# Who copies the turned probabilities out of PSUM, and three blocks of a decoder step made one

## The chip, the cores and the metric

One Trainium2 chip, all eight cores. Every core runs the same program on its own share of the data; the cores do not talk to each other. The time is that of the slowest core, in device microseconds (us). A core has TensorE (PE in the profile: matmuls and transposes into PSUM), VectorE (DVE), ScalarE (ACT), GpSimd (POOL) and SyncE (SP, which here only issues DMAs). Each engine works its own queue in the order in which the instructions were written and waits on semaphores where the code says so.

## What is computed

One layer of a hybrid decoder: RMS norm, a combined input projection, three groups of heads (latent attention, trailing mean pooling, a Conformer convolution), gates, an output projection, a second norm, and the residual. Cut to what matters here:

```python
h = rms_norm(x, p['norm_pre'])
z = h @ p['w_in']
c_q, c_kv, k_r, u_pool, u_conv, gate = jnp.split(z, SPLIT_AT, axis=-1)
...
s = mla_scores(qa_b, qr_b, ckv, krope)
s = jnp.where(pos[None, :] <= qp_b[:, None], s, -jnp.inf)
p = jax.nn.softmax(s, axis=-1).astype(ckv.dtype)
return jnp.einsum('bhqk,bkr->bqhr', p, ckv)
...
o_att = jnp.einsum('blhr,rhd->blhd', o_lat, p['w_uv']).reshape(B, L, ATT_W)
mixed = jnp.concatenate([o_att, y_pool, y_conv], axis=-1) * jax.nn.silu(gate)
out = rms_norm(mixed @ p['w_out'], p['norm_post'])
return (x + out, ...)
```

A prompt has 2048 tokens and 1024 channels; beside it 8 samples of 4 new tokens each attend to 2048 cached ones.

## The kernel before

Numbers are held as two float32r halves, high and low: a "split" is a ScalarE copy (high) and a VectorE subtraction (low), and a product is three matmuls (`PASSES`).

**Stage 1** (`stage1`) computes the latent keys of all 17 token tiles on every core. A list `steps` sets the order on every engine; tile p has its X step at p, its copy of z and its squares two and three steps later, and groups of four tiles ("quads") go through E1 to E6: mean and power, rotary keys on GpSimd, three scaled copies of the keys on ScalarE (`three_keys`, E4, line 505), the turn on TensorE (`turn_latents`, E5, lines 434 and 438), and the split of what was turned (E6). After the last tile the step OWN makes the core's own query products and splits three weight slabs (slabs 2, 3 and 4) in one go; POOL and CONV are two more products of the core's own rows. SP's queue loads 1.4 MB of query weights (`load_query_weights`) ahead of slabs 4 and 5. The stage is an `nc.Block` of its own, so all engines meet when it ends.

**Stage 1b** (`stage1b`) is a second program in a second block. The list `extras` orders the remaining input products (q, c, p, g), the query path (n, u, a), the samples' attention (d...) and the first four score units (s); VectorE and ScalarE take its results in the order `taking`, each from one of eight PSUM banks. A small reduction (`same`) stands at VectorE's start.

**Stage 2** (`stage2`, same block) is the prompt's attention: eight items (strip of 64 queries times group of four heads), each of two pairs. Per item i: T turns the first two banks of probabilities, S computes the scores of a later pair, R turns the denominators, V(i, 0) and V(i, 1) alternate between `values` of one bank and `turn` of the bank two further on. A bank of turned probabilities (128x512, in one of two PSUM banks, `TB`) is copied to `probT` in SBUF by `take`: even banks by ScalarE (line 1385), odd ones by VectorE (line 1437). On ScalarE stand, in the same queue, the exponentials of the pair that comes next (`exps`, line 697, one per 512 keys; up to four of them per pair); they are written after the first two banks of a V step. `scores` of a pair whose PSUM bank is still to be read waits for the exponential four units back, and T waits for all exponentials of its item. In VectorE's queue stand the maxima (line 683), their negatives (line 692) and the taps of the convolution (line 710). Small products (`filler_at`: PL, MEAN, VAR, VROWS, PW) are hung behind certain V steps.

**Stage 3** (`stage3`) is a third block: all engines meet, then the heads' values are expanded (line 1578, all eight heads), gated (line 1635), split (lines 1610 and 1631), and the output product runs over eight slabs of `w_out` (line 1589, 192 matmuls), then the second norm, the residual `xres` and the stores.

Of the kernel before, what the change touches and what calls it, by code (L numbers as in the profile page):

```python
# [26 lines left out]
P = 128  # L27
D_MODEL = 1024
# [88 lines left out]
def stage1(nc, a, k):  # L117

    ctx = ExitStack()
    with ctx:  # L120
# [3 lines left out]
        def sem(name):  # L124
            return ctx.enter_context(nc.semaphore("s1_" + name))
# [59 lines left out]
        WARM_START, WARM_TILE = 16, 6  # L185

# [27 lines left out]

        DEEP = 9
# [18 lines left out]
        with nc.Block() as block:  # L234
            @block.sync
            def _(sp):
                def load_x(p):
                    if p >= 5:

                        sp.wait_ge(s["x_lo"], before(p) + 1)  # L240
                    sp.dma_start(xr_of(p), a["xT"][p - 1, :, :, :]).then_inc(x_ld[place_of(p)], 16)

                def load_slab(n):
                    sp.dma_start(ring[:, n % SLOTS, :, :], a["slabs"][n, :, :, :]).then_inc(k["slab_ld"][n % SLOTS], 16)

                def load_own(part):
                    two = slice(2 * part, 2 * part + 2)
                    sp.dma_start(xo[:, two, :], a["xo"][:, two, :]).then_inc(xo_ld[part], 16)

                def load_query_weights():  # L250

                    sp.wait_ge(s["xo_sum"], KC - 1)
                    w_uq, w_ukT, _, sin_q = query_weights(k)
                    for dst, src in ((w_uq, "w_uq"), (w_ukT, "w_ukT"), (sin_q, "sin_q")):
                        sp.dma_start(dst, a[src]).then_inc(k["uq_ld"], 16)

                def store_latents(q):
                    sp.wait_ge(s["lat"], upto(q))
                    sp.wait_ge(s["kr3"], q + 1)
                    if q == 0:  # L260
                        sp.dma_start(a["ckv_s"], lat[0:DEC, TILES, :]).then_inc(s["outs"], 16)
                        sp.dma_start(a["krope_s"], kr3[0:DEC, 0, 0:ROPE]).then_inc(s["outs"], 16)
                        return
                    r = slice((q - 1) * BANK, q * BANK)
                    sp.dma_start(a["ckv_p"][r, :].rearrange("(j p) n -> p j n", p=P), lat[:, 4 * q - 4:4 * q, :]).then_inc(s["outs"], 16)
                    sp.dma_start(a["krope_p"][r, :].rearrange("(j p) n -> p j n", p=P), kr3[:, :, 0:ROPE]).then_inc(s["outs"], 16)

                for part, loaded in enumerate(wkv_ld):
                    blocks = slice(part * KC // 4, (part + 1) * KC // 4)
                    sp.dma_start(wkv_raw[:, blocks, :], a["w_kv"][:, blocks, :]).then_inc(loaded, 16)  # L270
                    if part == 1:
                        load_x(1)
                load_x(2)
                load_x(3)
                sp.dma_start(ident[:, :], a["ident"]).then_inc(s["idt"], 16)
                for step, n in steps:
                    if step == "X" and n <= PLACES:
                        for p in range(5 if n else 4, PLACES):
                            if n == max(before(p), 0):
                                load_x(p)  # L280
                        if n == 0:
                            sp.dma_start(g_kv[:, :], a["kv_norm"].broadcast_to([P, KV_RANK])).then_inc(s["consts"], 16)
                            sp.dma_start(cst[:, :, :], a["cs_tok"]).then_inc(s["consts"], 16)
# [1579 lines left out]
```

## Time and profile before

| | us |
|---|---|
| median of 3 runs | 304.78 (303.58 to 304.94) |
| the profiled execution | 302.94 |
| its span, first to last instruction of the slowest core (core 6) | 301.4 |
| spans of the eight cores | 300.8, 294.7, 301.1, 296.4, 299.6, 295.0, 301.4, 294.7 |
| busy in the span: PE / DVE / ACT / POOL | 274.4 / 197.3 / 143.5 / 63.5 |

The page cuts the span into 40 slices of 7.5 us:

```profile
PE   7799989899879999998999999999999999889970
DVE  1355789998523777946667579799898723366515
ACT  3426786874524353464617543553444542463310
PEclk9799999999979999999999999999999999999995
```

A digit is the busy share of a slice in tenths; PEclk is the TensorE clock that was granted. Stage 1 fills the first 12 slices, stage 1b the next 8, stage 2 those up to the 35th, and stage 3 the rest.

### The profile page before, as it was taken

To read this page: it belongs to the slowest core of one execution; us is meant where nothing else is said; L and a number is where in the kernel's file an instruction comes from. 1 tells how busy PE (TensorE), PEld (TensorE's weight loads), DVE (VectorE), ACT (ScalarE), POOL (GpSimd) and SP (SyncE) were. 2 spreads that over 40 slices of the span, in tenths; PEclk is the share of its full clock that TensorE was granted. 3 is DMA by queue.
4 is the path that set the end of the run, shared out by engine and by line. 5 is a ranking of instruction groups with operands and counts; after the bars stand their busy time and mean duration, and the time that the engine had idled before them with its cause. 6 is when DMAs were issued, how large, how long until landed. Compare 5 with 4: busy or idle time off the path is not lost. (4 is left out here: it accounts for less than half of the span.)

```text
span 301.4 us, 6061 instructions; the slowest of 8 cores (294.7 to 301.4 us)
## 1 busy us (share of the span) xinstructions
PE 274.4 (91%) x1820; PEld 242.8 (81%) x1826; DVE 197.3 (65%) x428; ACT 143.5 (48%) x325; POOL 63.5 (21%) x92
## 2 busy tenths in 40 slices
PE   7799989899879999998999999999999999889970
PEld 7699989799768998887986777687777888679960
DVE  1355789998523777946667579799898723366515
ACT  3426786874524353464617543553444542463310
POOL 1014085838342600000008400000000001001223
PEclk9799999999979999999999999999999999999995
DMA  5978868709134960465424000000000000083004
GB/s 142 299 253 247 234 202 235 231 25 344 52 86 120 310 218 2 102 166 133 151 52 138 1 2 1 0 2 0 3 0 1 2 0 0 3 301 121 0 2 142
DMA packets 21583, 32.59 MB, mean 108 GB/s; under 512 B 9452, under 2 KB 14704, under 8 KB 21424
## 3 DMA queue, kind: packets, MB, share of 16 engines
q1 hardware_dynamic: 20384, 30.43, 33.4%
q0 software_dynamic: 448, 1.31, 1.7%
q10 hardware_dynamic: 720, 0.46, 0.5%
q8 instruction: 16, 0.26, 0.4%
q14 instruction: 15, 0.12, 0.1%
HBM read 28.94 MB, written 2.47 MB: 104 GB/s over the span
## 5 line engine op out<-in xcount | busy, mean ns | idle before, releaser
L663 PE MATMUL ps<-xo,ws 128*128 128x260 f32 (+2 forms) x336 | 51.9, 312 | 0.2 <-DVE ws L651 0.2
L663 PEld LDWEIGHTS ps<-xo,ws 128*128 128x128 f32 x336 | 48.9, 193 | 1.2 <-issue 1.1
L388 PE MATMUL ps<-xT 128*128 128x256 f32 (+1 forms) x136 | 42.4, 313 | 3.0 <-DVE xT L559 3.0
L1322 PE MATMUL ps<-probT,lat 128*128 128x256 f32 x160 | 41.2, 383 | 1.6 <-DVE probT L1437 1.1
L389 PE MATMUL ps<-wkv,xT 128*128 128x320 f32 (+1 forms) x136 | 42.2, 312 | 0.0
L1322 PEld LDWEIGHTS ps<-probT,lat 128*128 128x128 f32 x160 | 27.8, 190 | 6.4 <-issue 3.9
L387 PE MATMUL ps<-wkv,xT 128*128 128x160 f32 (+1 forms) x119 | 29.7, 249 | 2.0 <-DVE wkv L601 2.0
L683 DVE TENSOR_REDUCE mx<-ps 128x1 f32<-128x512 f32 x40 | 26.9, 687 | 6.7 <-PE ps L675 4.3
L710 DVE SCALAR_TENSOR_TENSOR y<-aT,cols,y 128x320 f32<-128x320 f32 x60 | 29.7, 543 | 0.0
L388 PEld LDWEIGHTS ps<-xT 128*128 128x128 f32 (+1 forms) x136 | 24.9, 183 | 4.2 <-issue 3.8
L651 DVE TENSOR_TENSOR ws<-ring,ws 128x1024 fp32r<-128x1024 f32 x14 | 17.3, 1240 | 16.0 <-ACT ws L656 15.7
L1385 ACT ACTIVATE probT<-ps 128x512 f32<-128x512 f32 x20 | 12.0, 598 | 31.8 <-PE ps L1310 31.8
L697 ACT ACTIVATE prob<-ps,nm 128x512 f32<-128x512 f32 x38 | 25.6, 690 | 2.6 <-DVE nm L692 2.6
L389 PEld LDWEIGHTS ps<-wkv,xT 128*128 128x128 f32 (+1 forms) x136 | 25.3, 186 | 0.0
L1589 PEld LDWEIGHTS ps<-mixed,out_w 128*128 128x128 f32 x192 | 23.1, 188 | 0.4 <-issue 0.4
L387 PEld LDWEIGHTS ps<-wkv,xT 128*128 128x128 f32 (+1 forms) x119 | 21.8, 183 | 2.1 <-issue 2.1
L1589 PE MATMUL ps<-mixed,out_w 128*128 128x260 f32 x192 | 23.4, 283 | 0.0
L1310 PE MATMUL ps<-ident,prob 128*128 128x128 f32 x160 | 22.8, 273 | 0.2
L1310 PEld LDWEIGHTS ps<-ident,prob 128*128 128x128 f32 x160 | 19.3, 141 | 3.7 <-issue 1.0
L1437 DVE COPY probT<-ps 128x512 f32<-128x512 f32 x20 | 13.8, 689 | 11.5 <-PE ps L1310 11.0
L672 PE MATMUL ps<-latT,qa 128*128 128x512 f32 x40 | 17.8, 444 | 1.1 <-ACT own_place L697 0.7
L656 ACT ACTIVATE ws<-ring 128x1024 fp32r<-128x1024 f32 x14 | 14.5, 1047 | 8.8 <-DMA ring<-in_slabs 5.6
(222 smaller groups left out, 498.5 us busy)
## 6 DMA issues: line engine op xcount, KB each, us to landing
ring<-in_slabs SPq DMA_DIRECT2D x24, 512.0 KB, 4.7
tile_place<-in_xT SPq DMA_DIRECT2D x12, 512.0 KB, 5.6
ring<-in_xT SPq DMA_DIRECT2D x4, 512.0 KB, 7.8
own_place<-in_xo SPq DMA_DIRECT2D x4, 388.0 KB, 5.8
xres<-in_xo SPq DMA_DIRECT2D x1, 1040.0 KB, 5.8
out_ckv_p<-lat SPq DMA_DIRECT2D x4, 256.0 KB
own_place<-in_w_uq SPq DMA_DIRECT2D x1, 1024.0 KB, 7.0
qst<-qr SPq DMA_DIRECT2D x24, 32.0 KB, 2.6
```

The costliest lines, as they stand in the source:

```text
L387: pe.matmul(z_of(p, 0), xT[:, p % 2, 1, kc, 0:rows], wkv[:, kc, 0, :], start=False, stop=False)
L388: pe.matmul(pairs, xT[:, p % 2, 0, kc, 0:rows], xT[:, p % 2, :, kc, 0:rows], start=(kc == 0), stop=(kc == KC - 1))
L389: last = pe.matmul(both, xT[:, p % 2, 0, kc, 0:rows], wkv[:, kc, :, :].rearrange("p i n -> p (i n)"), start=(kc == 0), stop=(kc == KC - 1))
L651: eng.tensor_tensor(ws[place][:, 1, :, :], raw, f32(ws[place][:, 0, :, :]), ALU.subtract).then_inc(s["slab_lo"], 1)
L663: last = pe.matmul(out, w[:, pw, kc, :], x(px, kc), start=(kc == 0 and m == 0), stop=(kc == KC - 1 and m == 2))
L672: pe.matmul(bank[:, :], q_hi, k["latT"][:, 0, keys], start=True, stop=False)
L683: dve.reduce_max(dst, src, AXX).then_inc(k["mx_done"], 1)
L697: act.activation(dst, bank[:, :], ACT.Exp, bias=k["nm"][:, n, 1:2], accum_out=k["dsum"][:, n, j:j + 1]).then_inc(k["exp"], 1)
L710: dve.scalar_tensor_tensor(y[:, c, :, :], src, tap, y[:, c, :, :], ALU.mult, ALU.add).then_inc(k["conv"], 1)
L1310: last = pe.transpose(TB[fill_no[x] % 2][:, at:at + P], prob[:, (2 * i + e) % 4, kt * P:(kt + 1) * P], ident[:, :])
L1322: last = pe.matmul(OB[:, 0:2 * P], lat[:, kt, :], probT[:, fill_no[x] % 4, at:at + 2 * P], start=(kt == 0), stop=(kt == top))
L1589: last = pe.matmul(OB[m % 2][:, 0:NO], ws[m % SPLITS][:, pw, kc, :], mixed2[:, px, kc, :], start=(q == 0 and t == 0), stop=(q == KC - 1 an ...
```

## The change

Three things are done at once.

1. In stage 2 ScalarE copies every bank of turned probabilities of items 0 to 6; in item 7 the two engines still alternate. The samples' fillers move: MEAN from V(6, 0) to V(5, 1), VAR from V(6, 1) to V(6, 0), VROWS from V(7, 0) to V(6, 1).
2. The three blocks become one; the meeting points are replaced by waits on single semaphores. Each engine still runs one body of code per stage, and branches from one to the next.
3. Work moves across the old borders. In stage 1, only slabs 2 and 3 are split at OWN and slab 4 at POOL (two steps later, behind `three_keys` of the last full quad); SP loads slabs 4 and 5 ahead of the query weights, and slabs 6 and 7 at POOL. In stage 1b the reduction `same` moves to step dl 0 on VectorE. At the end, heads 0 to 3 are expanded, gated and split around V(7, 1), the order of the output product's blocks becomes 4, 5, 0, 1, 6, 7, 2, 3, and `xres` is loaded behind the last turn.

```diff
+        SPLIT_IN = {"OWN": (2, 3), "POOL": (4,)}
...
-                        if n == PLACES - 1:
-                            load_query_weights()
...
                             sp.wait_ge(s["wq_lo"], m + 1)
                             load_slab(m + SLOTS)
-                sp.wait_ge(s["outs"], 32 * (QUADS + 1))
+                    load_query_weights()
+                if step == "POOL":
+                    for m in range(2):
+
+                        sp.wait_ge(k["w_lo"], m + 1)
+                        load_slab(m + 2 + SLOTS)
...
-                    elif step == "OWN":
-                        for m in range(2, 2 + SPLITS):
+                elif step in ("OWN", "POOL"):
+                    for m in SPLIT_IN[step]:
                             split_slab(act, {"slab_hi": k["w_hi"], "slab_lo": k["w_lo"]}, k, k["ws"], None, m, False, 2)
...
-            turned = ident[:, :].rearrange("p (g c) -> p c g", g=4).unsqueeze(1).broadcast_to([P, 4, DR, 4])
-            dve.reduce_sum(same[:, :, :], turned, AXX).then_inc(s["same"], 1)
...
+                elif kind == "dl" and n == 0:
+
+                    turned = ident[:, :].rearrange("p (g c) -> p c g", g=4).unsqueeze(1).broadcast_to([P, 4, DR, 4])
+                    dve.wait_ge(*k["keys_stored"])
+                    dve.reduce_sum(same[:, :, :], turned, AXX).then_inc(s["same"], 1)
...
-        filler_at = {("V", 3, 0): [("PL", 0)], ("V", 3, 1): [("PL", 1)], ("V", 6, 0): [("MEAN", 0)],
-                     ("V", 6, 1): [("VAR", 0)], ("V", 7, 0): [("VROWS", 0)], ("V", 7, 1): [("PW", 0), ("PW", 1)]}
+        filler_at = {("V", 3, 0): [("PL", 0)], ("V", 3, 1): [("PL", 1)], ("V", 5, 1): [("MEAN", 0)],
+                     ("V", 6, 0): [("VAR", 0)], ("V", 6, 1): [("VROWS", 0)], ("V", 7, 0): [("UV", 0), ("UV", 1)],
+                     ("V", 7, 1): [("PW", 0), ("PW", 1)]}
...
-            if n % 2 != parity:
+            if parity != (n % 2 if x[0] == len(items) - 1 else 0):
                 return
...
+                    if step == LAST:
+
+                        act.wait_ge(*k["pool_mixed"])
+                        for q in (0, 1):
+                            mixed_hi(act, k, q)
+                        take(act, copy, xs[0], 0)
+                        for c in range(2):
+                            activated(c)
+                        take(act, copy, xs[2], 0)
+                        for q in (2, 3):
+                            act.wait_ge(k["mix"], q - 1)
+                            mixed_hi(act, k, q)
+                        continue
...
+                    if step == LAST:
+
+                        for hp in (0, 1):
+                            gate_heads(dve, k, SB[2 + hp], hp)
+                        for q, x in ((0, xs[1]), (2, xs[3])):
+                            mixed_lo(dve, k, q)
+                            if q == 0:
+                                mixed_lo(dve, k, 1)
+                            take(dve, copy, x, 1)
+                        mixed_lo(dve, k, 3)
...
-        BLOCKS = (4, 5, 6, 7, 0, 1, 2, 3)
...
+            act.wait_ge(*k["conv_mixed"])
+            for q in range(HP, KC):
+                if BLOCKS[q] < HP:
+                    act.wait_ge(k["mix"], BLOCKS[q] + 1)
+                mixed_hi(act, k, q)
...
-            stage1(nc, a, k)
...
             k["sems"] = ctx
             block = main.enter_context(nc.Block())
+            stage1(nc, a, k, block)
             stage1b(nc, a, k, block)
...
         stage2(nc, a, k, block)
+        stage3(nc, a, k, block)
         main.close()
-        stage3(nc, a, k)
```

Stage 2 on ScalarE's queue, from V(5, 1) to the start of V(6, 0); line 1385 (now 1444) is the copy of a turned bank, line 697 (now 704) an exponential. Before:

```order
L1385 ACTIVATE probT<-ps0 128x512
L697 ACTIVATE prob,dsum<-ps4,nm 128x512
L697 ACTIVATE prob,dsum<-ps5,nm 128x512
L697 ACTIVATE prob,dsum<-ps6,nm 128x512
L697 ACTIVATE prob,dsum<-ps7,nm 128x512
L1385 ACTIVATE probT<-ps0 128x512
L656 ACTIVATE out_w2<-ring 128x1024
L1429 ACTIVATE rden<-ps3 128x256
```

Now, from the second copy of V(5, 1) on:

```order
L1444 ACTIVATE probT<-ps1 128x512
L704 ACTIVATE prob,dsum<-ps4,nm 128x512
L704 ACTIVATE prob,dsum<-ps5,nm 128x512
L704 ACTIVATE prob,dsum<-ps6,nm 128x512
L704 ACTIVATE prob,dsum<-ps7,nm 128x512
L1502 ACTIVATE ysq<-yc 128x520
L1444 ACTIVATE probT<-ps0 128x512
L1444 ACTIVATE probT<-ps1 128x512
L663 ACTIVATE out_w2<-ring 128x1024
L1499 ACTIVATE rden<-ps3 128x256
```

The copy of the odd bank (ps1), which VectorE made before, now stands between the copy of the even bank and the first exponential.

The end of stage 1 on ScalarE's queue; ws0 to ws2 are slabs 2 to 4, kr3 the three copies of the keys, junk the squares of a tile. Before:

```order
L656 ACTIVATE ws0<-ring 128x1024
L656 ACTIVATE ws1<-ring 128x1024
L656 ACTIVATE ws2<-ring 128x1024
L473 ACTIVATE zt<-ps0 128x160
L480 ACTIVATE junk,y<-zt 128x128
L505 ACTIVATE kr3<-kr,y 128x96 x4
L480 ACTIVATE junk,y<-zt 128x128
```

Now:

```order
L663 ACTIVATE ws0<-ring 128x1024
L663 ACTIVATE ws1<-ring 128x1024
L481 ACTIVATE zt<-ps0 128x160
L488 ACTIVATE junk,y<-zt 128x128
L513 ACTIVATE kr3<-kr,y 128x96 x4
L488 ACTIVATE junk,y<-zt 128x128
L663 ACTIVATE ws2<-ring 128x1024
```

The split of slab 4 moved from ahead of the last quad's keys to behind them.

The start of stage 3 on ScalarE's queue. Before:

```order
L1399 ACTIVATE ya<-yc,cols 128x260 x2
L1729 UNCONDITIONAL_BRANCH
L1604 UNCONDITIONAL_BRANCH
L1610 ACTIVATE mixed2<-mixed 128x260 x8
L1619 ACTIVATE sq3<-ps2 128x260
```

Now:

```order
L1444 ACTIVATE probT<-ps0 128x512
L1458 ACTIVATE ya<-yc,cols 128x260 x2
L1444 ACTIVATE probT<-ps0 128x512
L1153 ACTIVATE mixed2<-mixed 128x260 x2
L1684 UNCONDITIONAL_BRANCH
L1153 ACTIVATE mixed2<-mixed 128x260 x4
L1696 ACTIVATE sq3<-ps0 128x260
```

One of two branches is gone, and four of the eight copies of `mixed` went ahead of it.

## Rows read from the trace of the kernel before

**Rows 1.** Page, part 1: busy us (share of the span) x instructions, TensorE and VectorE.
```profile
PE 274.4 (91%) x1820; PEld 242.8 (81%) x1826; DVE 197.3 (65%) x428; ACT 143.5 (48%) x325; POOL 63.5 (21%) x92
```
**Rows 2.** Cores: span and granted clock, two neighbours.
```profile
core 1: 294.7 us, clock 0.985
...
core 6: 301.4 us, clock 0.978
```
**Rows 3.** Timeline, PE, core 6, stage 1's end: start, us, what [idle before <-releaser].
```profile
79.30 0.61 PE L438 MATMUL ps<-ident,kr 128*96 128x128 f32 x4 [1.34 <-ACT kr L505]
...
86.15 0.61 PE L438 MATMUL ps<-ident,kr 128*96 128x128 f32 x4 [1.99 <-ACT kr L505]
86.52 6.06 PE L663 MATMUL ps<-xo,ws 128*128 128x388 f32 x24
93.05 0.62 PE L877 MATMUL ps<-ident,root_x 128*128 128x128 f32 x4 [0.48 <-PEq L234]
93.43 4.54 PE L663 MATMUL ps<-xo,ws 128*128 128x388 f32 x24
```
**Rows 4.** Timeline, core 6, 68 to 85 us: ACT, then DVE, then POOL.
```profile
76.56 1.06 ACT L656 ACTIVATE ws<-ring 128x1024 fp32r<-128x1024 f32 x1 [5.59 <-DMA ring<-in_slabs]
84.83 1.17 ACT L505 ACTIVATE kr<-kr,y 128x96 f32<-128x96 f32 x4 [3.79 <-POOL kr L330]
...
72.19 2.65 DVE L651 TENSOR_TENSOR ws<-ring,ws 128x1024 fp32r<-128x1024 f32 x2 [0.26 <-DVE mean_x L624]
80.19 0.16 DVE L639 SCALAR_TENSOR_TENSOR y<-y 128x4 f32<-128x4 f32 x1 [0.58 <-ACT junk L480]
...
72.46 1.30 POOL L330 TENSOR_TENSOR kr<-rope 128x64 f32<-128x64 f32 x1
```
**Rows 5.** Timeline and stretches (PE, PEld, DVE, ACT, POOL busy, PEclk, DMA, GB/s), stage 1b.
```profile
92.90 1.07 DVE L1013 TENSOR_REDUCE same<-ident 128x128 f32<-128x512 f32 x1 [4.67 <-PEq L234]
...
119.05:127.70 8.65, 8.65 (x66) 7.51 (x66) 8.65 (x22) 4.38 (x19) 0.00 (x0) 1.00 0.38 86
...
140.77 0.29 PE L915 MATMUL ps<-ident,mx_d 128*128 128x128 f32 x1 [0.97 <-DVE mx_n L1081]
```
**Rows 6.** Timeline, core 6, stage 2: TensorE and ScalarE around V(5, 0) and V(6, 1).
```profile
216.91 0.60 ACT L1385 ACTIVATE probT<-ps 128x512 f32<-128x512 f32 x1 [0.92 <-PE ps L1310]
217.41 0.68 ACT L697 ACTIVATE prob<-ps,nm 128x512 f32<-128x512 f32 x1
217.46 0.60 PE L1310 MATMUL ps<-ident,prob 128*128 128x128 f32 x4
218.32 0.47 PE L672 MATMUL ps<-latT,qa 128*128 128x512 f32 x1 [0.26 <-ACT prob L697]
218.78 0.68 DVE L1437 COPY probT<-ps 128x512 f32<-128x512 f32 x1
...
244.64 0.62 ACT L1385 ACTIVATE probT<-ps 128x512 f32<-128x512 f32 x1
245.40 1.97 PE L1322 MATMUL ps<-probT,lat 128*128 128x256 f32 x8
```
**Rows 7.** Waits of TensorE: what for, us in total, times, longest.
```profile
PE ps L1322 <- DVE probT L1437: 1.1, 2, 0.6
```
**Rows 8.** Timeline, core 6: table loads, and the start of stage 3.
```profile
161.93 1.28 ACT L697 ACT_TABLE_LOAD   x1
...
260.48 1.99 PE L1366 MATMUL ps<-ya,pw 128*128 128x260 f32 x8
263.28 1.28 ACT L1610 ACT_TABLE_LOAD   x1 [2.95 <-PEq L1729]
263.32 1.10 PE L1578 MATMUL ps<-olat,w_uv 128*64 128x260 f32 x8 [0.85 <-PEq L1729]
...
266.01 0.66 PE L1578 MATMUL ps<-olat,w_uv 128*64 128x260 f32 x4 [0.69 <-DVE mixed L1635]
266.60 1.60 PE L1589 MATMUL ps<-mixed,out_w 128*128 128x260 f32 x11
```

More of the change, by code:

```diff
@@ L862, in _ @@
                 kind, n = x
+                if kind == "rows":
+                    pe.wait_ge(*k["z_read"])
+                if x == ("c", 1):
+                    pe.wait_ge(*k["turned_read"])
                 b, count = number[x] % NE, number[x] // NE
@@ L1112, in _, with head_values, gate_heads, mixed_hi @@
                     conv_tap(dve, k, m)
+BLOCKS = (4, 5, 0, 1, 6, 7, 2, 3)
+def head_values(pe, k, bank, hp):
+    for e in range(2):
+        h = 2 * hp + e
+        last = pe.matmul(bank[e * VDIM:(e + 1) * VDIM, 0:NO], k["w_uv"][:, h * VDIM:(h + 1) * VDIM], k["olat"][:, h, :], start=True, stop=True)
+    last.then_inc(k["uv"], 1)
+def gate_heads(dve, k, bank, hp):
+    dve.wait_ge(k["uv"], hp + 1)
+    dve.tensor_tensor(k["mixed"][:, hp, :], bank[:, 0:NO], k["gates"][:, hp, :], ALU.mult).then_inc(k["mix"], 1)
+def mixed_hi(act, k, q):
+    act.activation(k["mixed2"][:, 0, BLOCKS[q], :], k["mixed"][:, BLOCKS[q], :], ACT.Copy).then_inc(k["mix_hi"], 1)
+def mixed_lo(dve, k, q):
+    kc = BLOCKS[q]
+    dve.wait_ge(k["mix_hi"], q + 1)
+    dve.tensor_tensor(k["mixed2"][:, 1, kc, :], k["mixed"][:, kc, :], f32(k["mixed2"][:, 0, kc, :]), ALU.subtract).then_inc(k["mix_lo"], 1)
 def stage2(nc, a, k, block):
@@ L1187, in stage2 @@
         m_no = {x: n for n, x in enumerate(m_users)}
+        k["pool_mixed"], k["conv_mixed"] = ((s["m_free"], m_no[x] + 1) for x in (("PL", 1), ("PW", 1)))
+        k["all_turned"], k["items_out"] = (s["tb_done"], len(fills)), (s["ob_free"], len(items))
         def pw_bank(n):
@@ new lines, in _ @@
+        @block.tensor
+        def _(pe):
+            pe.wait_ge(*k["items_out"])
+            for hp in (2, 3):
+                if hp == 3:
+                    pe.wait_ge(k["mix"], 1)
+                head_values(pe, k, UB[hp], hp)
+            for m in range(KC):
+                pe.wait_ge(s["slab_lo"], m + 1)
+                if m >= 2:
+                    pe.wait_ge(s["copy"], m - 1)
+                for q, kc in enumerate(BLOCKS):
+                    if m == 0:
+                        pe.wait_ge(k["mix_lo"], q + 1)
+                    for t, (pw, px) in enumerate(PASSES):
+                        last = pe.matmul(OB[m % 2][:, 0:NO], ws[m % SPLITS][:, pw, kc, :], mixed2[:, px, kc, :], start=(q == 0 and t == 0), stop=(q == KC - 1 and t == 2))
+                last.then_inc(s["out"], 1)
+            pe.wait_ge(s["sq_sum"], KC - 2)
+            for c, c0 in enumerate(CUTS):
+                pe.matmul(SS[:, c:c + 1], sq_sum[:, c0:c0 + P], ones[:, 0:1], start=(c == 0), stop=False)
+            pe.wait_ge(s["sq"], KC)
+            for c, c0 in enumerate(CUTS):
+                last = pe.matmul(SS[:, c:c + 1], sq[:, (KC - 1) % 2, c0:c0 + P], ones[:, 0:1], start=False, stop=(c == len(CUTS) - 1))
+            last.then_inc(s["ss"], 1)
+            pe.wait_ge(s["rs"], 1)
+            for c, c0 in enumerate(CUTS):
+                last = pe.transpose(RB[:, c0:c0 + P], rs[:, c:c + 1].broadcast_to([P, P]), ident[:, :])
+            last.then_inc(s["rows"], 1)
```

920 lines of the change are left out of this document (447 added, 473 removed).

## Prediction

> **What bounds the kernel now.** I read the page's busy times first: TensorE is busy 274.4 of the 301.4 us, VectorE 197.3, ScalarE 143.5 [rows 1]. Only what makes TensorE wait, or lets it stop waiting, can move the end. Next the cores: even cores take 299.6 to 301.4 us, odd ones 294.7 to 296.4, and the slowest, core 6, has the lower granted clock too [rows 2]; the even cores set the time, so all that follows is read from core 6. Then the list of TensorE's waits, to see that no single one is large, and then the timeline around the few places that the change touches. In [rows 3] the reader is to see two waits of 1.34 and 1.99 us for the keys, and behind the second a product of 24 matmuls that takes 6.06 us where the same product takes 4.54 seven us later. In [rows 6] he is to see how closely ScalarE's exponentials run ahead of TensorE in stage 2. The profiled execution took 302.94 us, 1.84 below the median of 304.78; I sum against it and add the 1.84 at the end.
>
> **The end of stage 1: -2.3 us (from -3.5 to -0.6).** ScalarE's split of slab 4 waits 5.59 us for the slab's DMA and starts at 76.56 [rows 4]. Behind it in the queue stand the three copies of quad 3's keys, though GpSimd has had the keys ready since 73.76 (72.46 + 1.30 [rows 4]), and then the copy of the last tile's z. TensorE waits 1.34 us for the former [rows 3]. With the split moved behind them the copies start at 73.8 and end near 75.2, four us before TensorE asks: the 1.34 wait goes. The last quad is a chain of its own: z, squares, mean and power, then rotary keys on GpSimd, then ScalarE at 84.83, for which TensorE waits 1.99 [rows 3, 4]. Its link on VectorE stands at 80.19, waiting for the squares [rows 4]. In the new order the squares are ready at about 75.9, but VectorE must first subtract slab 4 (1.33 for one, 2.65 for two in [rows 4]), which it can only after ScalarE's 1.06: 75.9 + 1.06 + 1.33 = 78.3. So the last quad comes 1.9 earlier. TensorE itself comes 1.34 earlier to it, and so waits about 1.4 there in place of 1.99. Gain so far 1.9. Against it: the query weights (1.4 MB) now come after slabs 4 and 5, and the stores of quad 3's keys, for which ScalarE waits before it fills their buffer again, come behind these in SP's queue. No row has this price. It is between 0 and the 1.9 itself; I take 0.2, since quad 3's keys are ready four us earlier. The border: TensorE waits 0.48 for the block's end [rows 3], and I take 0.6 with the branches around it. -1.9 + 0.2 - 0.6 = -2.3. The bounds: the stores eat the 1.9 and only the border is left (-0.6), or they cost nothing and most of the clock's loss, below, goes too (-3.5).
>
> The product in 6.06 us runs at the half clock for part of its time (1.2 instead of 2.4 GHz), after TensorE had waited 1.99; the same at full clock is 4.54 [rows 3]. As a wait of about 1.4 remains at this place, I don't count these 1.52 us as won. They are a rival.
>
> **Stage 1b: +1.1 (0 to 1.1).** The reduction `same` takes 1.07 us, now in 4.67 idle us of VectorE at 92.90. It moves into a stretch in which VectorE is busy 8.65 of 8.65 us, and the chain behind it ends in a wait of TensorE for VectorE of 0.97 at 140.77 [rows 5]. What VectorE gets more there is late there, so I take all of it; zero if the 0.97 hides elsewhere. The step hangs on the stored keys too, which are long done.
>
> **Stage 2: +7.1 (4.8 to 8).** A bank's copy costs ScalarE 0.49 from start to the next start (216.91 to 217.41), VectorE 0.68. The exponentials stand at a pitch of 0.67, and start right behind the copy of the even bank at 217.41; TensorE's next scores wait for the first of them and start at 218.32 [rows 6]. Now the odd bank's copy stands ahead of the exponentials. It can't start before its turn has ended, and that begins at 217.46 and takes 0.60: so the copy starts at 218.21 and the exponentials at 218.21 + 0.49 = 218.70, not 217.41. The cost is **not the copy's 0.49 but the wait of the whole queue for the turn**: 1.29. TensorE's scores at 218.32 already wait for the exponential, so this delay passes to it in full: +1.29 in V(5, 0).
>
> V(6, 1) shows the same the other way round: the take of the last even bank at 244.64 follows straight behind the last exponential, and TensorE's `values` at 245.40 starts right behind the take [rows 6]. A later exponential pushes all three: +1.25.
>
> Going through all steps with their own times in this manner (the copy's start is the turn's end + 0.15; the next thing that waits is a score, T, or a take), eight of the V steps that carry exponentials cost: V(2, 1) 0.58, V(3, 1) 0.49, V(4, 0) 0.78, V(4, 1) 0.45, V(5, 0) 1.29, V(5, 1) 1.27, V(6, 0) 1.01, V(6, 1) 1.25. Sum 7.12. Relief on VectorE: TensorE waits for VectorE's copies only twice, 1.1 us together [rows 7], and the steps above already have that in. The moved fillers hide parts of V(5, 1) and V(6, 0), which is in their numbers. The lower bound lets each of the eight absorb 0.29 more in slack of TensorE (-2.3); the upper takes back the cover of one filler (+0.9).
>
> **The end of stage 2 and the border: -0.9 (-3.0 to +0.3).** VAR, VROWS and the denominators come earlier: -0.7. Heads 0 to 3 are expanded in stage 2 instead of stage 3: +0.9 there. A take now stands behind `mixed_lo` of a head pair on VectorE: +0.5 (0 to 1). At the border, PW ends at 262.47 and the output product starts at 266.60, 4.13 us, with a branch (0.85), a table load of ScalarE and two waits for `mixed` between [rows 8]; its first slab then takes 2.92. Of these 7.05 us the new order needs 5.45: two expansions left (1.0), then TensorE is held by VectorE's gate of the last heads, the table load of 1.28 ahead of ScalarE's copies, and their splits. -1.6. Sum -0.9.
>
> The branch into stage 3's body remains in the new order, and so, I think, does the load: in stage 2 the second Exp load stands at 161.93, 1.28 us, where two bodies meet inside one block, without any other function between [rows 8]. The Trainium skill says of this in "ScalarE activation tables: per-element evaluation and per-set limits" (Table sets in the compiler and the runtime) that the back end places the loads block by block; by that rule the load stays, and the trace of stage 2 agrees (1.28 us at 161.93). "ScalarE: Activation LUTs" (Table sets: the hidden batching unit) would have a plain copy need no load at all, as it is in every set; by it the sum would be 1.3 smaller. The row at 263.28 has a load ahead of plain copies, so I keep it.
>
> **Sum:** -2.3 + 1.1 + 7.1 - 0.9 = +5.0. That is 307.9 against the profiled 302.94, and 304.78 + 5.0 = **309.8** against the median.
>
> **The rivals.**
> *B, the joins outweigh.* The clock stays up behind the keys (-1.5), the table load of the last stage goes (-1.3), `same` hides (-1.1) and the exponentials cost no more than 4.8: about -2.3 - 1.5 + 0 + 4.8 - 2.2 = -1.2 at best, +1 in the middle: 305.8. For it: the odd cores have no clock loss and are 6 us shorter [rows 2]. Against it: the wait of 1.4 that remains, and that each of the three must go well.
> *C, faster.* The mechanism: exponentials are not what TensorE waits for in stage 2 but VectorE's copies, and ScalarE, with 48% busy, has room for the others [rows 1, 7]. Then stage 2 costs nothing, or gives back its 1.1: -2.3 + 1.1 - 1.1 - 0.9 = -3.2, so 301.6. It decides as soon as the exponentials' lead over the scores is more than 1.3 us. Against it: at 218.32 that lead is nothing [rows 6].
> *D, the new waits cost the clock.* Two waits of over 1 us come after one another in V(5, 0) to V(6, 1); before 86.52 one of 1.99 was followed by a loss of 1.5 [rows 3]. Two such losses of 1.52: +5.0 + 3.0 = +8.0, 312.8. Against it: the waits here are shorter than 1.99, and the one of 1.34 at 79.30 was followed by no visible loss.
> *E, the stores.* The keys' stores wait behind the query weights, and ScalarE's last copies of stage 1 with them, for half of the 1.9: +1, 310.8.
> *F, the change does not do what it says:* every engine still runs separate bodies and loads its tables again, so that "one block" gives only the 0.48 and 0.85 of [rows 3, 8]; that is in my sum.
>
> **How the numbers follow.** Forecast 0.62; B 0.13; C 0.07; D 0.10; E 0.08. The time is the forecast's. With stage 1 at -3.5, `same` at 1.1, stage 2 at 4.8 and the border without its table load (-2.2) the sum is +0.2, so the range begins at **305.0**; it ends at **312.5**, just short of D. Outside are C, D and the lower part of B, under 2 in 10 with the part of D inside. A measurement of this kernel can tell about 0.5% from no change, 1.5 us: faster means below 303.3, slower above 306.3. Faster 0.07 (C). The same 0.13 (B). Slower 0.80 (the forecast, D, E).
>
> **What would show each step right or wrong.** In stage 2, the first exponential of V(5, 0) should follow the odd copy and start 1.3 us later against its even turn, and TensorE's list of waits should have ScalarE's exponentials and copies on top, with 6 to 8 us; if they have under 3, stage 2 is wrong. VectorE's copies should be gone from the list. At the end of stage 1 one wait for the keys should be gone and one of 1.4 remain; the granted clock between 83 and 93 us tells forecast from B. TensorE's wait for `mx_n` should rise from 0.97 to 2. A table load should stand ahead of stage 3's first copy. The prediction would be wrong as a whole if the exponentials had a lead over the scores which core 6's timeline does not show for the other steps, or if TensorE's waits only moved to where it now waits anyway.

## The result

The changed kernel is **slower: 1.0222 times the time before, interval 1.0184 to 1.0261**, which on 304.66 us is +6.8 us, 311.4; two executions took 311.06 and 310.76. The interval is clear of no change, but not of 2%. Forecast were +5.0 and 309.8, with a range from 305.0 to 312.5. (Of every kernel here some executions run with the cores of one die at a lower clock; the ratios and the stretches below leave them out, the changed kernel's plain median of 318.47 us does not.)

The page of the changed kernel, part 1, to set against [rows 1]:

```profile
PE 276.1 (89%) x1820; PEld 243.8 (79%) x1826; DVE 188.1 (61%) x412; ACT 152.2 (49%) x341; POOL 63.2 (20%) x92
```

VectorE gave 9.2 us of work away and ScalarE took 8.7. TensorE runs the same 1820 instructions, is busy 1.7 us longer, and its span is 8.1 longer. Spans and granted clock of four cores:

```profile
core 2: 306.9 us, clock 0.977
...
core 4: 309.5 us, clock 0.973
core 5: 309.3 us, clock 0.973
core 6: 301.4 us, clock 0.988
```

The cores differ by 8 us, so no single core's span tells what the change did. What does is a cut of TensorE's time at four instructions that every version has. The view of one line's instructions gives the first and the last start of each, here of core 4 after the change: the last turned keys, the sample's maximum `mx_n`, the turned banks of probabilities, and the output product.

```profile
L446 PE MATMUL ps<-ident,kr x17: 183/273/287, 36.0 to 83.6; 128*96 128x128 f32 x16, 4*96 4x4 f32 x1
...
L930 PE MATMUL ps<-ident,mx_d x1: 294/294/294, 138.2 to 138.2; 128*128 128x128 f32 x1
...
L1364 PE MATMUL ps<-ident,prob x160: 272/273/301, 162.5 to 264.9; 128*128 128x128 f32 x160
...
L1669 PE MATMUL ps<-mixed,out_w x192: 277/282/386, 270.3 to 295.0; 128*128 128x260 f32 x192
```

The differences of these starts are six stretches: I to the last turned keys (83.6), II from there to `mx_n` (138.2 - 83.6 = 54.6), III to the first turned bank (24.3), IV to the last one (102.4), V to the last matmul of the output product (30.1), VI to the span's end (14.5). In us, the slowest core of each kernel and the spread over its eight cores:

| | I | II | III | IV | V | VI | span |
|---|---|---|---|---|---|---|---|
| before, core 6 | 86.5 | 54.3 | 22.7 | 94.7 | 31.5 | 11.7 | 301.4 |
| after, core 4 | 83.6 | 54.6 | 24.3 | 102.4 | 30.1 | 14.5 | 309.5 |
| difference | -2.9 | +0.3 | +1.6 | +7.7 | -1.4 | +2.8 | +8.1 |
| before, all cores | 81.2-87.2 | 52.7-54.3 | 22.7-22.8 | 94.6-94.8 | 31.4-31.5 | 11.2-11.8 | |
| after, all cores | 81.7-84.2 | 53.1-54.6 | 22.7-24.3 | 102.4-102.5 | 30.0-30.1 | 11.2-14.5 | |

Stretch IV is the same in all eight cores to 0.1 us, before and after: here the change costs 7.7. Stretch V gives 1.4 to 1.5 back. The other four differ from core to core, by 1.5 (II) to 3.3 us (VI) after the change. So the -2.9 of stretch I in the table sets one core beside another: the mean of the eight cores went from 84.1 to 83.2.

What TensorE waits for, core 4 after the change (what for, us in total, times, longest); ahead of these stands only a wait of stage 1, 2.9 us in four times:

```profile
PE ps L679 <- ACT prob L704: 2.7, 4, 1.6
PE ps L446 <- ACT kr L513: 2.3, 1, 2.3
PE ps L1376 <- ACT probT L1444: 2.0, 2, 1.5
...
PE ps L930 <- DVE mx_n L1099: 2.0, 1, 2.0
PE ps L1364 <- ACT prob L704: 1.6, 3, 0.9
...
PE ps L1390 <- DVE den L1531: 1.1, 2, 0.9
PE ps L1404 <- DVE y L717: 0.7, 1, 0.7
```

ScalarE's exponentials and copies in stage 2 are three of these rows, 2.7 + 2.0 + 1.6 = 6.3 us. Before, the larger waits of this kind in stage 2 were 1.1 for VectorE's copies [rows 7] and 0.4 for exponentials ahead of scores. The place V(5, 0), against [rows 6]:

```profile
218.28 0.60 ACT L1444 ACTIVATE probT<-ps 128x512 f32<-128x512 f32 x1 [0.92 <-PE ps L1364]
218.84 0.60 PE L1364 MATMUL ps<-ident,prob 128*128 128x128 f32 x4
219.59 0.60 ACT L1444 ACTIVATE probT<-ps 128x512 f32<-128x512 f32 x1 [0.70 <-PE ps L1364]
220.08 0.68 ACT L704 ACTIVATE prob<-ps,nm 128x512 f32<-128x512 f32 x1
...
221.00 0.47 PE L679 MATMUL ps<-latT,qa 128*128 128x512 f32 x1 [1.56 <-ACT prob L704]
...
251.63 1.97 PE L1376 MATMUL ps<-probT,lat 128*128 128x256 f32 x8 [1.45 <-ACT probT L1444]
```

ScalarE has copied the even bank, then stands 0.70 us for the odd bank's turn, and the first exponential starts 1.80 after the even copy instead of 0.50. TensorE's scores wait 1.56 instead of 0.26.

### The profile page after: what moved, and what is told of

Same layout as the page of the kernel before. It is cut to its first block, busy times and chain, and to the rows that moved or that the text cites. A ratio compares the mean times of both kernels' runs of the same rounds, so it can differ in the third digit from the quotient of the medians.

```text
span 309.5 us, 6057 instructions; the slowest of 8 cores (301.4 to 309.5 us)
## 1 busy us (share of the span) xinstructions
PE 276.1 (89%) x1820; PEld 243.8 (79%) x1826; DVE 188.1 (61%) x412; ACT 152.2 (49%) x341; POOL 63.2 (20%) x92
## 4 chain that ended last, share of the span: by engine, by line
PE 57%; ACT 12%; DVE 11%; issue 11%; DMA 5%; SPq 1%; DVEq 1%; ACTq 0%; POOL 0%; another core or an unknown queue 0%; POOLq 0%
PE ps L670 10%; PE ps L1669 7%; PE ps L1376 7%; PE ps L1364 4%; PE ps L396 4%; ACT prob L704 4%; PE ps L397 4%; PE ps L679 3%; PE ps L680 3%; PE ps L682 3%; PE ps L681 3%; DMA ring<-in_w_kv 2%; DMA out_krope_p<-kr 2%; PE ps L897 2%; PE ps L395 2%
## 5 line engine op out<-in xcount | busy, mean ns | idle before, releaser
L670 PE MATMUL ps<-xo,ws 128*128 128x260 f32 (+2 forms) x336 | 53.4, 319 | 0.2 <-DVE ws L658 0.2
L670 PEld LDWEIGHTS ps<-xo,ws 128*128 128x128 f32 x336 | 50.4, 199 | 1.2 <-issue 1.1
L690 DVE TENSOR_REDUCE mx<-ps 128x1 f32<-128x512 f32 x40 | 27.6, 691 | 17.6 <-PE ps L682 14.2
L1444 ACT ACTIVATE probT<-ps 128x512 f32<-128x512 f32 x36 | 20.6, 597 | 33.6 <-PE ps L1364 33.6
L658 DVE TENSOR_TENSOR ws<-ring,ws 128x1024 fp32r<-128x1024 f32 x14 | 17.3, 1242 | 13.2 <-ACT ws L663 12.9
L1669 PE MATMUL ps<-mixed,out_w 128*128 128x260 f32 x192 | 24.3, 284 | 0.6 <-DVE mixed L1160 0.4
L1364 PE MATMUL ps<-ident,prob 128*128 128x128 f32 x160 | 22.8, 273 | 1.7 <-ACT prob L704 1.6
L565 DVE TENSOR_TENSOR xT<-tile_place,xT 128x1024 fp32r<-128x1024 f32 (+1 forms) x13 | 16.4, 1260 | 3.6 <-ACT xT L472 3.6
L1343 POOL TENSOR_TENSOR vr<-ve,half_k 128x3 f32<-128x3 f32 x1 | 0.9, 884 | 72.9 <-DVEq L1593 72.9
```

Source lines behind the costliest of these rows:

```text
L670: last = pe.matmul(out, w[:, pw, kc, :], x(px, kc), start=(kc == 0 and m == 0), stop=(kc == KC - 1 and m == 2))
L690: dve.reduce_max(dst, src, AXX).then_inc(k["mx_done"], 1)
L1364: last = pe.transpose(TB[fill_no[x] % 2][:, at:at + P], prob[:, (2 * i + e) % 4, kt * P:(kt + 1) * P], ident[:, :])
L1444: return act.activation(dst, src, ACT.Copy)
L1669: last = pe.matmul(OB[m % 2][:, 0:NO], ws[m % SPLITS][:, pw, kc, :], mixed2[:, px, kc, :], start=(q == 0 and t == 0), stop=(q == KC - 1 an ...
```

## The experiments

Stretches I and VI differ from core to core in every version, so each experiment is read by the stretch that it aims at, and by its ratio where the edit is large enough. All stretches, as the spread over the cores (of run 1 over six cores, without 2 and 3):

| | I | II | III | IV | V | VI |
|---|---|---|---|---|---|---|
| 1 alternate | 83.8-89.4 | 53.1-54.6 | 22.7-24.3 | 97.7-97.8 | 29.7-29.8 | 11.5-13.6 |
| 2 rule alone | 81.7-89.0 | 52.8-55.3 | 22.7-24.2 | 102.2 | 31.4-31.5 | 11.8-12.7 |
| 3 copy after one exponential | 82.5-86.7 | 53.0-54.6 | 22.7-24.3 | 98.7-98.9 | 30.0-30.1 | 13.4-15.1 |
| 4 `same` early | 82.9-86.5 | 52.1-53.7 | 22.7-22.8 | 102.3-102.5 | 30.0-30.1 | 13.6-14.9 |
| 5 joined, alternating | 81.5-86.2 | 52.1 | 22.7-22.8 | 96.1-96.2 | 29.7-29.8 | 13.3-15.7 |
| 6 fillers alone | 82.0-87.4 | 52.7-55.9 | 22.7-22.8 | 96.2-96.3 | 31.5 | 11.4-13.2 |
| 7 store ahead | 82.6-85.7 | 53.1-54.7 | 22.7-24.3 | 102.4-102.5 | 30.0-30.1 | 11.7-15.7 |
| 8 `same` moved alone | 81.4-87.1 | 53.7-55.3 | 22.8-24.3 | 94.6-94.7 | 31.4-31.5 | 12.2-13.8 |
| 9 heads late | 82.7-85.3 | 52.1-52.2 | 22.7-22.8 | 94.6-94.7 | 32.0-33.1 | 13.0-16.6 |
| 10 joined again | 82.8-86.1 | 52.1-52.2 | 22.7-22.8 | 96.2-96.3 | 29.7-29.8 | 13.9-15.6 |

**1. The changed kernel, copies alternating again.**

```diff
-            if parity != (n % 2 if x[0] == len(items) - 1 else 0):
+            if parity != n % 2:
```

> The changed kernel with one part undone: in all items the even banks are copied by ScalarE and the odd ones by VectorE again; fillers, joins and moves stay. Theory Q (ScalarE's queue waits for the odd bank's turn, and the exponentials with it): the stretch from the first to the last turned bank, 94.7 us before and 102.4 after the change, falls to 95 or 96, and the whole by some 7 us, to about 304.5. Rival R (the lengthening is from the moved fillers and from heads 0 to 3 in stage 2): the stretch stays over 100 and the whole near 311.

Measured: IV falls from 102.4 to 97.8, where Q had 95 to 96 and R over 100. No ratio was had for this run. The one execution that could be set beside the others took 310.89, where 304.5 was expected, so a gain in the whole time is not shown. By the stretch the copies cost 4.6 us here, and **3.1 us of stretch IV come from something else**. Theory Q holds for 4.6 us, rival R for 3.1. Two of TensorE's rows in this kernel, core 1 (in brackets the idle time before, and its releaser), that are not so in the kernel before:

```profile
224.47 1.11 PE L1404 MATMUL ps<-y,avg 128*128 128x260 f32 x4 [0.74 <-DVE y L717]
...
247.96 0.40 PE L1390 MATMUL ps<-ident,den 128*128 128x128 f32 x2 [0.91 <-DVE den L1531]
```

MEAN, moved up to V(5, 1), waits for the last taps of the convolution; and the turn of the last denominators, ahead of which VAR used to stand, waits 0.91 instead of 0.18, which the kernel before has in core 4:

```profile
248.27 0.40 PE L1336 MATMUL ps<-ident,den 128*128 128x128 f32 x2 [0.18 <-DVE den L1461]
```

**2. The kernel before with the rule alone.**

```diff
-            if n % 2 != parity:
+            if parity != (n % 2 if x[0] == len(items) - 1 else 0):
```

(The PSUM bank is then named by the number of the copy instead of by the engine.)

> The kernel before with the rule for the copies alone: ScalarE copies every bank but in item 7. Three blocks, old fillers. Theory Q: +7 us, near 311.5, the stretch from the first to the last turned bank 101 to 102. Rival R: within 1 us of before, since the fillers and heads are where they were.

Measured: ratio 1.0185, interval 1.0065 to 1.0305, which is 5.6 us, from 2.0 to 9.3, where +7 was expected; IV 102.2 in all eight cores, V untouched, and III too but for core 3. **The rule alone costs 7.5 us of stretch IV** in the order of before. In the changed kernel it costs 4.6. One reason is that MEAN stands at V(5, 1) there: this run's wait of 1.57 for the exponentials ahead of T(6), first row, is gone after the change, where TensorE spends that time on MEAN and on a wait of 0.69 for its taps, second row (core 3). Run 1, in which the copies alternate, has that wait for the taps as well.

```profile
227.04 1.06 PE L1310 MATMUL ps<-ident,prob 128*128 128x128 f32 x8 [1.57 <-ACT prob L697]
```

```profile
226.26 1.12 PE L1404 MATMUL ps<-y,avg 128*128 128x260 f32 x4 [0.69 <-DVE y L717]
```

**3. The second copy behind the first exponential.**

```diff
-                    for x in xs[:2]:
+                    within = 0 < i < len(items) - 1
+                    for x in xs[:1 if within else 2]:
                         take(act, copy, x, 0)
...
-                        exps(2 * (i + 1) + half)
+                        exps(2 * (i + 1) + half, *xs[1:2])
```

(`exps` takes that bank after its first exponential.)

> The changed kernel, ScalarE still copies all banks, but the second bank's copy of a V step stands behind the first exponential and not ahead of it, so that ScalarE does not stand idle for the turn. Theory Q: most of the loss goes, the stretch takes 96 to 98 us and the whole 305 to 307. Rival W (it is the work of 18 more copies of 0.49 us on ScalarE that counts, not its wait): the stretch stays over 100 and the whole over 309.

Measured: IV 98.8, ratio 1.0136 (1.0097 to 1.0176). ScalarE makes exactly the same instructions as after the change, and 3.6 of the 4.6 us are gone. (It has 36 copies of a turned bank in both, against 20 before: 16 more, not the 18 of the expectation.) V(5, 0) in core 0:

```profile
215.85 0.68 ACT L704 ACTIVATE prob<-ps,nm 128x512 f32<-128x512 f32 x1
...
216.66 0.60 ACT L1444 ACTIVATE probT<-ps 128x512 f32<-128x512 f32 x1
...
216.77 0.47 PE L679 MATMUL ps<-latT,qa 128*128 128x512 f32 x1 [0.26 <-ACT prob L704]
```

The scores wait 0.26 again. So for 3.6 of the 4.6 us it was the place in the queue, ahead of work that was ready, and not the work; the work can have cost no more than the last 1.0 us, which no run takes apart. Stretch IV was expected at 96 to 98 and came out at 98.7 to 98.9. The whole time was forecast too low (305 to 307, measured some 309); the later `same` and the long stretch VI, 13.4 to 15.1, are still in it.

**4. `same` early in the changed kernel.** The reduction moves from the step dl 0 to behind VectorE's product `sg` of c 0.

```diff
                     frees(dve.tensor_tensor(sg[:, :], bank[:, 0:NX], rb[:, :], ALU.mult), x)
+                    if n == 0:
...
+                        dve.wait_ge(*k["keys_stored"])
+                        dve.reduce_sum(same[:, :, :], turned, AXX).then_inc(s["same"], 1)
...
-                elif kind == "dl" and n == 0:
...
-                    dve.wait_ge(*k["keys_stored"])
-                    dve.reduce_sum(same[:, :, :], turned, AXX).then_inc(s["same"], 1)
```

> The changed kernel with the small reduction `same` of 1.07 us moved forward on VectorE, to behind the first gate product of the convolution (about 96 us), where VectorE has 1.7 us free. Theory K: TensorE's wait for mx_n goes from 2.0 back to about 0.9, and with it the fall of the granted clock behind that wait, which five of eight cores show: -1 us in the cores without that fall, -2.6 in those with it, 309 or a little less. Rival L: the clock falls there whatever the wait is, so -1 us everywhere. Rival M: the 1 us is hidden later, no change.

Measured: TensorE waits 1.0 us for `mx_n` in all eight cores, stretch II's low end is 52.1 (53.1 after the change), and III is 22.7 to 22.8 in all eight cores, where five of eight had 24.2 to 24.3. Ratio 1.0165 (1.0044 to 1.0287), too wide to show 2 us by itself. The stretches' busy times (us, PE, PEld, DVE, ACT, POOL, granted clock, DMA share, GB/s) right behind `mx_n`, first core 4 after the change, then core 4 of this run:

```profile
138.20:143.20 5.00, 4.96 (x27) 4.83 (x28) 2.55 (x6) 3.39 (x6) 0.00 (x0) 0.66 0.76 173
```

```profile
135.80:140.80 5.00, 5.00 (x40) 4.84 (x41) 2.98 (x7) 3.60 (x7) 0.00 (x0) 1.00 0.76 182
```

27 matmuls instead of 40 in 5 us: TensorE is busy all the time. The mean granted clock of 0.66 means 1.2 instead of 2.4 GHz for 3.4 us of the 5 (5.00 x 0.34 / 0.5).

**8. `same` moved alone, in the kernel before.**

```diff
...
-            dve.reduce_sum(same[:, :, :], turned, AXX).then_inc(s["same"], 1)
             for x in taking:
...
+                elif kind == "dl" and n == 0:
...
+                    dve.reduce_sum(same[:, :, :], turned, AXX).then_inc(s["same"], 1)
```

> The kernel before with `same` alone moved to VectorE's queue at dl 0, as the change has it. Theory K: TensorE's wait for mx_n grows from 1.0 to 2.0 in every core, and in some cores the granted clock falls for 3.4 us behind it, which costs these 1.5 more between mx_n and the first turned bank (24.2 instead of 22.7): +1.1 to +2.6, 306 to 307.5. Rival L: the clock's fall belongs to the joined blocks, and here it is +1.1 in all cores.

Measured: ratio 1.0034 (1.0003 to 1.0065), about 1 us (0.1 to 2.0), where 1.1 to 2.6 was expected. TensorE's wait for `mx_n` is 1.9 to 2.1 in all cores, II's low end goes from 52.7 to 53.7, and III is 24.2 to 24.3 in six of eight. So the fall needs no joined blocks. Why the whole is about 1 us slower and not 2 is not shown; the interval leaves room for both.

**6. The fillers alone, in the kernel before.**

```diff
-                     ... ("V", 6, 0): [("MEAN", 0)],
-                     ("V", 6, 1): [("VAR", 0)], ("V", 7, 0): [("VROWS", 0)], ...
+                     ... ("V", 5, 1): [("MEAN", 0)],
+                     ("V", 6, 0): [("VAR", 0)], ("V", 6, 1): [("VROWS", 0)], ...
```

> The kernel before with MEAN, VAR and VROWS alone moved, as the change moves them. My prediction had counted this as a gain of 0.7 us. Theory F (from the stretches of the alternating run): MEAN then waits 0.7 for VectorE's taps in V(5, 1), and VAR no longer stands between the last step of item 6 and the denominators' turn, which then waits 0.9 instead of 0.2: the stretch from the first to the last turned bank grows from 94.7 to 96.2, the whole by 1.5. Rival: the cost of 3.1 in that run is the early heads' alone, and the stretch stays at 94.7 or falls.

Measured: IV 96.2 to 96.3, that is +1.5, and ratio 1.0079 (1.0036 to 1.0122). Two rows of core 3 hold the 1.5: 0.74 in front of MEAN, and 0.91 in front of the denominators, where the kernel before has 0.18.

```profile
223.15 1.11 PE L1350 MATMUL ps<-y,avg 128*128 128x260 f32 x4 [0.74 <-DVE y L710]
...
246.64 0.40 PE L1336 MATMUL ps<-ident,den 128*128 128x128 f32 x2 [0.91 <-DVE den L1461]
```

**7. The store ahead of the slabs.** In the changed kernel ScalarE's copies of the last keys wait, in six of eight cores, here core 4, not for the keys but for the store of the keys before them, whose buffer they fill (in core 2 that wait ends at 82.31, though GpSimd had the keys at 79.89):

```profile
81.96 1.17 ACT L513 ACTIVATE kr<-kr,y 128x96 f32<-128x96 f32 x4 [4.29 <-DMA out_krope_p<-kr]
```

```diff
-                if step == "STORE":
+                if step == "STORE" and n != QUADS - 1:
                     store_latents(n)
...
                 if step == "POOL":
+                    store_latents(QUADS - 1)
```

> The changed kernel with the store of quad 3's keys issued ahead of slabs 6 and 7 instead of behind them. Theory S: that store is what ScalarE waits for before it fills the keys' buffer again, 0 to 2.2 us by core; it goes in all cores, TensorE's wait for the last keys falls from 1.6 to 3.9 (by core) to about 1.7 in each, and the last keys are turned by 85 at the latest; the slowest core ends up to 1 us earlier. Rival: the store still waits behind the query weights, and the waits stay as they are.

Measured: the wait for the last keys is 1.6 to 1.7 in seven cores and 2.5 in core 4, where after the change it was 1.6 to 3.9. Copies of core 2, which now wait for the keys themselves:

```profile
82.88 1.17 ACT L514 ACTIVATE kr<-kr,y 128x96 f32<-128x96 f32 x4 [3.65 <-POOL kr L339]
```

In core 4 they still wait for the store. Something else went with the wait. Behind the last keys TensorE's granted clock had fallen in four of eight cores after the change (1, 2, 4 and 5, with waits of 2.3 to 3.9; 0.66 to 0.76 over the next 5 us), and stretch II there is 54.3 to 54.6; here it fell in core 4 alone, and II is 53.1 to 53.2 in the other seven. The whole time did not follow: ratio 1.0164 (1.0082 to 1.0246), not to be told from after. Stretch I still runs to 85.7, where 85 was expected at the latest.

**5 and 10. A version that undoes the dear parts.** The changed kernel with alternating copies, the fillers where they were (VROWS with the two early head products at V(7, 0)), `same` early and the store ahead. The joins, the early heads and the moved slab split stay. The two runs are the same kernel. Beside the edits of runs 1, 4 and 7:

```diff
-                     ... ("V", 5, 1): [("MEAN", 0)],
-                     ("V", 6, 0): [("VAR", 0)], ("V", 6, 1): [("VROWS", 0)], ("V", 7, 0): [("UV", 0), ("UV", 1)],
+                     ... ("V", 6, 0): [("MEAN", 0)],
+                     ("V", 6, 1): [("VAR", 0)], ("V", 7, 0): [("VROWS", 0), ("UV", 0), ("UV", 1)],
```

> The changed kernel with four things put right: the copies alternate between ScalarE and VectorE; MEAN, VAR and VROWS hang where they hung before; `same` stands early on VectorE; the store of quad 3's keys goes ahead of slabs 6 and 7. Joins, the early heads and the moved slab split stay. My account by stretches: 95.5 to 96.3 us from the first to the last turned bank (94.7 before, 102.4 after the change; the early heads cost 1.2 to 1.5 of it), 30.0 from there to the last output matmul (31.5 before), 52.2 from the last turned keys to mx_n (52.8 before), so 0.5 to 1 us under the kernel before, and any gain of stage 1 on top: 302 to 304.5. If the joins cost something that no stretch shows, it is over 305.

> The joined alternating kernel once more, beside the kernel before in five rounds, since few undisturbed executions were had. Its first had 302.5 and 302.8 where the kernel before had 305.2 as the middle of its undisturbed ones. By my account of the stretches (A 83 to 86, then 52.1, 22.8, 96.2, 29.7) it is 1.0 us quicker than before from the last turned keys to the last output matmul, and 1 to 2 quicker up to there, less what the stores lose when both cores of a pair end together (up to 4): 302 to 304, a ratio of 0.990 to 0.997. If the overlapping stores take it all, the ratio is 1.00.

Measured: stretches II to V at 52.1, 22.8, 96.2 and 29.7, as the expectation had them; the wait for the last keys 1.6 to 1.7 in all eight cores. The first of the two runs gave no ratio (302.52 and 302.77 us beside some 305 of the kernel before); the second gives **ratio 0.9937, interval 0.9901 to 0.9974: faster than the kernel before** by 0.6%, a small step but clear of no change. Its cores now end within 2.3 us of each other:

```profile
core 1: 299.1 us, clock 0.984
core 2: 299.7 us, clock 0.980
core 3: 300.8 us, clock 0.980
```

**9. The same with heads 0 to 3 in stage 3.**

```diff
-... ("V", 7, 0): [("VROWS", 0), ("UV", 0), ("UV", 1)],
+... ("V", 7, 0): [("VROWS", 0)],
...
-            for hp in (2, 3):
...
+            for hp in (0, 1, 2, 3):
                 if hp == 3:
                     pe.wait_ge(k["mix"], 1)
-                head_values(pe, k, UB[hp], hp)
+                head_values(pe, k, (ps[2], ps[3], ps[1], ps[2])[hp], hp)
```

(Their gates and splits on VectorE and ScalarE move to the start of stage 3 with them.)

> The joined alternating kernel with heads 0 to 3 expanded, gated and split in stage 3 again, behind the last turned bank, in the new order of the blocks. It parts what the joins give from what the early heads give. Theory H (the early heads only move 1.2 to 1.5 us from the end into stage 2): the stretch from the first to the last turned bank is 94.7 to 94.9 (96.2 with early heads), that from there to the last output matmul 31 to 31.5 (29.7), the whole within 0.5 us of the kernel with early heads. Rival: the early heads hide in the last turns' waits and are worth their 1.8 in full, and this is 1.5 us slower.

Measured: IV 94.7, V 32.0 to 32.1 in six of eight cores, ratio 0.9940 (0.9899 to 0.9981). The early heads cost 1.5 in IV and give 2.3 in V, so 0.8 net, between the two theories (0 and 1.8); the two versions' times can't be told apart. And V without them is 32.0 or more, where 31 to 31.5 was expected and the kernel before has 31.5: **the join at stage 3 alone gives nothing**, in this order of ScalarE's and VectorE's work.

## Why the prediction was right, and where it was wrong

The direction and the size hold; the range does too (311.4 in 305.0 to 312.5). The mechanism that the prediction puts first, exponentials behind the wait for the odd bank's turn, is shown. Several of its terms are off, and that the sum is near is in part luck: two errors of over 2 us cancel, and two costs at the end of the list have no term. By its steps:

- **End of stage 1, -2.3.** One wait for the keys is gone, as forecast. What remains was forecast as 1.4 and is 1.6 to 1.7 where nothing else is late (core 3, core 6) and up to 3.9 (core 2) where the store is: rival E, priced there at +1, is real in six cores, up to 2.2 us, and run 7 takes it away in all but one. The gain itself is not shown. Stretch I has a mean of 84.5 over the profiles of the four kernels with the old stage 1 and of 84.1 over those with the new one, though the latest core of each came at 87.1 to 89.0 with the old, and at 84.2 to 86.7 with the new but for run 1 (89.4). The border between the blocks, -0.6 of the -2.3, lies in stretch II, whose low end went from 52.7 to 52.1 in run 4.
- **Stage 1b, +1.1.** Right in the wait: 0.97 before at 140.77 [rows 5], 1.97 now, so that with the border's -0.6 the low end of stretch II rose by 0.4. Missing was what followed it. The clock's fall was named as rival D, but in stage 2, whose stretch IV is equal in all cores to 0.1 us; it came behind `mx_n`, in five of eight cores, at 1.5 us.
- **Stage 2, the queue: +7.1.** The mechanism (exponentials behind the wait for the odd turn) is shown by run 3, and the place V(5, 0) to the tenth: the exponentials 1.29 later forecast, 1.30 measured in the scores' wait (1.56 - 0.26). Set at the same TensorE instructions beside the kernel before (core 4 of both), run 2 falls behind by 0.30 early, and then at eight places by 0.49, 0.47, 0.86, 0.53, 1.34, 1.28, 0.94 and 1.30, together 7.5; the prediction's eight were 0.58, 0.49, 0.78, 0.45, 1.29, 1.27, 1.01 and 1.25. But the prediction says that the cover by the moved fillers is in its numbers, and it is not: these are the costs without it. With the fillers moved (the changed kernel beside run 1) the sixth and the seventh, V(5, 1) and V(6, 0), are -0.52 and 0.45, and the whole is 4.6, just under the prediction's 4.8 to 8.
- **The fillers: -0.7 was wrong in sign.** The step as the prediction put it was "VAR, VROWS and the denominators come earlier: -0.7". Run 6 shows +1.5 for moving them together with MEAN and nothing else. VAR in front of the denominators' turn had hidden VectorE's work on them, and MEAN was moved to where its taps were not ready. In the changed kernel part of this is repaid, since MEAN covers the exponentials of T(6), so that stretch IV grows by 7.7; by the prediction's terms (7.1 - 0.7 + 0.9 + 0.5) it would be 7.8. That the two agree to 0.1 is chance: the fillers' term was 2.2 too low, and the queue's was 2.5 too high, since the rule costs 4.6 in this order (run 1) and not 7.1. The early heads, +0.9 + 0.5 for heads and takes, are 1.6 between runs 6 and 1.
- **The border: -1.6.** Stretch V gave 1.4 to 1.5. Run 9 gives the gain to the early heads and none of it to the join. The table load is where it was forecast, ahead of plain copies; the row of core 4:

```profile
270.00 1.28 ACT L1153 ACT_TABLE_LOAD   x1 [4.44 <-DVE mixed L1604]
```

  Both bodies now stand in one block, and the load is placed at the head of the second all the same. The Trainium skill's rule in "ScalarE activation tables: per-element evaluation and per-set limits" (Table sets in the compiler and the runtime), that loads are placed per block of the program, agrees if a body reached by a branch is such a block. By the Trainium skill's "ScalarE: Activation LUTs" (Table sets: the hidden batching unit), where a copy is in every set, a load ahead of plain copies would not be needed. The trace has it, and the 1.3 us were not saved.
- **The end of the kernel: no term at all.** Stretch VI took 11.7 in the slowest core before and 14.5 after. This, +2.8, with the clock's +1.6 in III, is more than what separates +5.0 from the +8.1 of the two profiled executions. Core 6 after the change has neither, and the shortest stretch I of the eight (81.7); its span is 301.4 us against 309.5.
- **Rival C** fell: TensorE's waits for VectorE's copies are gone from core 4's list but for one of 0.3, and were worth 1.1 against the 6.3 of the new ones. **Rival B** fell too, 305.8 against 311.4: of its conditions the clock stayed up behind the keys in four cores of eight, as many as before, the table load stayed, `same` did not hide, and the exponentials cost 4.6. Only in the version without the rule and the moved fillers (run 10) do the joins and moves outweigh. The odd cores' 6 us, which spoke for B, lie mostly in stretch I; the clock behind the keys is 1.5 of them.

What stays open: how much the end of stage 1 gains; why stretch I differs by 2.5 to 7.3 us between the cores of one execution; and what makes the last stores late (below), which was seen and not tested.

## What to carry to other kernels

Moving a copy from an engine with more work to one with less costs what the copy makes wait behind it: before moving, look at what is ready in that queue when the copy's input is not, and put the copy behind the first such piece. A small product in front of a chain's result may be the cover of that chain's latency, so price its removal by the wait that it leaves. And cut the time at fixed instructions, core by core: the spread over eight cores was 0.1 us in the stretch that the change touched, and up to 8 in the spans.

## What the hardware showed that was not expected

**The clock behind a wait.** The twelve profiled kernels have 94 cores to read, eight each but six in run 1. The granted clock fell for 3.4 us right behind the wait for `mx_n` (0.66 over the next 5 us) in 22 of the 39 cores in which that wait took 1.9 to 2.1 us, and in none of the 55 in which it took 1.0 (1.3 in one). The same wait was 2.0 in core 3 of run 2, without an edit there, and there the clock fell too. So one more microsecond of waiting cost 1.5 us on top of itself, though not in every core. Behind the wait for the last keys it is the same: a lower clock in the next 5 us in 25 of the 42 cores with waits of 1.93 to 4.02 us, and in none of the 52 with 0.65 to 1.86. What decides between the cores with the same wait stays open.

**The last stores.** From VectorE's last operation to the span's end a core takes 2.7 to 3.7 us where the neighbour in its pair (0 and 1, 2 and 3, and so on) ends 4 us or more away, each core's time counted from its own first instruction, and 5.5 to 7.8 where the two end within 1.2 us of each other, but for one core with 4.8 (core 0 of run 4). The DMA view of the last 12 us of run 7 (out<-in, queue, count, KB each, median us to landing), first core 4, whose neighbour ended 4.5 us earlier, then core 6, whose neighbour ended within 1 us:

```profile
out_yT<-oT SPq DMA_DIRECT2D x5, 130.0 KB, 2.5
```

```profile
out_yT<-oT SPq DMA_DIRECT2D x5, 130.0 KB, 5.0
```

In the kernel before the cores of each pair were 4.6 to 6.7 us apart and took 2.7 to 3.4, after the change cores 4 and 5 were 0.2 apart and took 6.1. So, if the neighbour is the cause, a change that evens the cores out pays some 3 to 4 us at the end, and the version of run 10, where they take 5.5 to 7.0, has it in its time. No run was made that sets two neighbours apart on purpose, so this is a relation that all profiles show and not a cause that an experiment has shown.
